# Second mixer's rounds: the low parts of the split weights, subtracted on GpSimd instead of VectorE

## The chip, the cores and the metric

The kernel runs on one core of a Trainium2 chip. The metric is the device time of one execution in microseconds, the median of three runs. The engines are TensorE (PE in the profile), VectorE (DVE), ScalarE (ACT), GpSimd (POOL) and SyncE (SP), which issues most of the transfers. Each has its own queue of instructions, worked off in order; they meet through semaphores.

## What is computed

Two transformer blocks, one after the other, on 512 tokens of 1024 channels, in float32. The change lies in the second block, in its two mixers. Cut to what matters:

```python
pl = modulate(rmsnorm(x, norm1_w), sh1, sc1) @ w_in          # 512 latent tokens
pc = modulate(rmsnorm(ctx, norm1_w), sh1c, sc1c) @ w_in      # 256 context tokens
# mLSTM mixer, 4 heads of 128: q, k = silu(dwconv2d(p[:, :1024])), v, output gate o, gates i and f
# HGRN mixer, 4 heads of 128: q, z forward, z backward, v, gate g; decays from lb and sigmoid(z)
ml = bidir(mlstm_scan, ...)      # head rmsnorm, times sigmoid(o)
hg = bidir(hgrn_scan, ...)       # head rmsnorm, times silu(g)
x = x + g1 * (concat([ml, hg]) @ w_out)
# then the convolutional feed-forward
```

`w_in` has 4624 columns. In the kernel a column block of 128 (one head of one of the projections) is one weight chunk of 128 x 1024: eight 128 x 128 tiles side by side.

## The kernel before

**Split products.** A product that has to be exact to nearly float32 is made of three: both operands are split into a high part, rounded to TensorE's faster format, and a low part, the rest. For a weight chunk ScalarE writes the high part (`mix_high`, L2328) into another place, and the low part is raw minus high, written over the raw chunk by VectorE (L3251):

```python
def mix_low(name):
    ve.wait_ge(hi_ready, SPLITS1 + SPLIT_AT[name] + 1)
    ve.tensor_tensor(low_of(name), half_ring[CHUNK_RAW[CHUNK_AT[name]]], value(high_of(name)), ALU.subtract)\
      .then_inc(split_ready, 1)
```

`project` on TensorE (L1613) waits for the high part and does 16 matmuls with it (L1620), then waits for the low part and does 8 more (L1625). In the text a *low* is one such subtraction, or what it gives.

**Rounds, steps and units.** The mixers run in four rounds (i = 0 to 3, one per head), each of 11 steps (n = 0 to 10). At step n TensorE first does *unit* n of the round (eight small matmuls, L1728; L1732 and L1738 for the wide ones): one level of the HGRN head's pairs of tokens. Seven of the 11 units need, from GpSimd, four subtractions of decay sums (`differences`, L1126 to L1129), then two exponentials on ScalarE (L2420, L2421), then products on VectorE (`decayed`, L2678 and L3383). Three pairs of buffers hold these (PLACES = 3), so `differences` for unit n+3 waits until TensorE has finished unit n. Between the units TensorE does the projections of the next head and the mLSTM of this one:

- step 0 and 1: `zf`, `zb` of the next head (in rounds 1 and 2), with the context part; step 3: `q`; step 4: `g` of this head; step 5: `mlq`; step 6: `mlk` with its context part; step 9: `mo` of this head.
- step 0 also the HGRN outputs of the head before (L1765), steps 5 to 7 the mLSTM's scores (L1789), steps 9 and 10 its outputs (L1806). In round 3 parts of the output projection (L1814) stand where the next head would.

VectorE's own queue has at step n: `decayed` for unit n+1, the low if there is one, `ml_divide` (L3441 to L3452, steps 0 and 10), the masked copy of unit n's result (`assemble`, L3398), which waits for TensorE's unit n, and then what the step has of gaps (L3419), sums (L3276), probabilities (`ml_probs`, L3428), heads (L3471, L3474). Step 10 ends with the depthwise convolution of the next head (`ml_convolve`: scaling L3338, 18 taps L3340).

The lows that the rounds hold are 21: `zb2`, `zb3` at step 1, `q1` to `q3` at step 2, `g0` to `g3` at step 4, `mlq1` to `mlq3` at step 5, `mlk1` to `mlk3` at step 6, `mo0` to `mo3` at step 8, `zf2`, `zf3` at step 10. Fifteen more are done before the rounds and aren't touched.

GpSimd's queue (L1148 to L1156) has in the rounds only `differences` for unit n+3 at step n, the two row-maximum transfers of the next head at step 5 (`row_max`, L1103) and the masks of the mLSTM's own blocks at step 8 (`mask_own`, L1140), which wait for `ml_probs`.

All these orders are written out by hand, engine by engine; nothing is moved by a scheduler.

Of the kernel before, what the change touches and what calls it, by code (L numbers as in the profile page):

```python
# [8 lines left out]
ALU = mybir.AluOpType  # L9
# [25 lines left out]
MH = 4  # L35
# [76 lines left out]
SPLITS1 = C0["mix"] - C0["merge"]  # L112
# [106 lines left out]
CHUNK_AT = {name: n for n, name in enumerate(MIX_CHUNKS)}  # L219
# [4 lines left out]
def chunk_places():  # L224

    raw, high, pairs = [], [], 0
    for n, name in enumerate(MIX_CHUNKS):
        if name in OUT_RAW:
            raw.append(OUT_RAW[name])
            high.append(None)  # L230
        elif n < EARLY:
            raw.append(n % WEIGHTS)
            high.append(None)
        else:
            x = 0 if name in (f"g{MH - 1}", f"mo{MH - 1}") else pairs % 2
            raw.append((0, 1)[x])
            high.append((3, 2)[x])
            pairs += 1
    return raw, high


CHUNK_RAW, CHUNK_HIGH = chunk_places()
SPLIT_AT = {name: n for n, name in enumerate(x for x in MIX_CHUNKS if x not in OUT_RAW)}
# [37 lines left out]
def two_block_program(nc, a, out):  # L281
    ctx = ExitStack()
    with ctx:
# [8 lines left out]
        def sem(name):  # L292
            return ctx.enter_context(nc.semaphore(name))
# [215 lines left out]
        half_ring = [ring[:, k // 2, k % 2 * DT * P:(k % 2 + 1) * DT * P] for k in range(WEIGHTS)]  # L509
# [91 lines left out]
        hi_ready, split_ready, split_used = sem("hi_ready"), sem("split_ready"), sem("split_used")  # L601
# [36 lines left out]
        for h in range(2):  # L638
# [8 lines left out]
            for k in range(2):  # L647
                n = ("re", "im")[(h + k) % 2]
# [17 lines left out]
        def value(part):  # L666

            return part.bitcast(F32)
# [20 lines left out]
        def finished(eng, *key):  # L689

            eng.wait_ge(acc_full, MIX_FULL[key])
# [26 lines left out]
        def high_of(name):  # L718

            n = CHUNK_AT[name]  # L720
            return early_hi[:, n % WEIGHTS] if n < EARLY else ring_r[:, CHUNK_HIGH[n]]

        def low_of(name):

            return ring_r[:, CHUNK_RAW[CHUNK_AT[name]]]
# [213 lines left out]
        def _(pool):  # L939
            step = Steps(pool, pool_step)  # L940

            def select(out, op, fill, base, pattern, mult):
                return pool.affine_select(out=out, in_=out, compare_op=op, fill=fill, base=base,
                                          pattern=pattern, channel_multiplier=mult)
# [153 lines left out]
            def row_max(i):  # L1098

                if i:  # L1100
                    pool.wait_ge(gap_ready, 2 * ST * i)
                for d in range(2):
                    pool.dma_start(cummax[:, d, :], m_scr[d, i, :].partition_broadcast(P)).then_inc(max_in, 16)  # L1103

            row_max(0)
            def differences(at):

                i, n = divmod(at, UNITS)
                if ORDER[n] >= DIAG:
                    return  # L1110
                m = LEVELS[ORDER[n]]
                pool.wait_ge(sums_ready, i + 1)
                if at >= PLACES:
                    finished(pool, "unit", at - PLACES, PARTS_OF[ORDER[(at - PLACES) % UNITS]] - 1)

                def split(x):
                    return x.rearrange("p (a b t m) -> p a b t m", a=TT, t=2, m=m)

                def upto(d, inclusive):

                    return sums_v[:, i % 2, d, CT:ST, inclusive:inclusive + P].rearrange("p a (b t m) -> p a b t m", t=2, m=m)

                k_, q_ = split(key_places[at % PLACES]), split(query_places[at % PLACES])
                half = [P, TT, P // (2 * m), m]
                mid_f, mid_b = (upto(d, 0)[:, :, :, 1, 0:1].to_broadcast(half) for d in range(2))
                pool.tensor_tensor(k_[:, :, :, 1], upto(1, 0)[:, :, :, 1], mid_b, ALU.subtract)  # L1126
                pool.tensor_tensor(k_[:, :, :, 0], mid_f, upto(0, 1)[:, :, :, 0], ALU.subtract)
                pool.tensor_tensor(q_[:, :, :, 0], mid_b, upto(1, 0)[:, :, :, 0], ALU.subtract)
                pool.tensor_tensor(q_[:, :, :, 1], upto(0, 1)[:, :, :, 1], mid_f, ALU.subtract).then_inc(diff_ready, 1)  # L1129

            def mask_own(i):

                for n in range(2 * TT):
                    b, d = divmod(n, 2)
                    if d == 0:
                        pool.wait_ge(p_ready, ST * i + CT + b + 1)
                    else:
                        read(pool, "s", i, CT + b)
                    w = weight(d, CT + b, b)
                    pool.tensor_tensor(w, w, causal[:, d], ALU.mult).then_inc(p_masked, 1)  # L1140
# [4 lines left out]
            for d, sign_ in enumerate((1, -1)):  # L1145
                step(pool.memset(causal[:, d], 1.0))
                step(select(causal[:, d], ALU.is_ge, 0.0, 0, [[sign_, P]], -sign_))
            for i in range(MH):  # L1148
                for n in range(UNITS):
                    if UNITS * i + n + PLACES < STEPS:  # L1150
                        differences(UNITS * i + n + PLACES)
                    if n == 5 and i + 1 < MH:
                        row_max(i + 1)
                    if n == 8:
                        mask_own(i)
# [1518 lines left out]
        def _(ve):  # L2674
# [198 lines left out]
            g = gsig.rearrange("p t n -> p (t n)")  # L2873
# [13 lines left out]
            for k in range(2):  # L2887
# [9 lines left out]
                if k == 0:  # L2897
                    n = KVG * NCMP
# [7 lines left out]
            n = CHUNKS - 1  # L2906
# [159 lines left out]
            n = C0["merge"]  # L3066
# [102 lines left out]
            for h in range(2):  # L3169
                n, q, t = C0[f"up1_{h}"], SPLIT0[f"up1_{h}"], T0[f"up1_{h}"]  # L3170
# [12 lines left out]
                n, q, t = C0[f"down1_{h}"], SPLIT0[f"down1_{h}"], T0[f"down1_{h}"]  # L3183
# [35 lines left out]
            n = NMOD * DT  # L3219
# [31 lines left out]
# [5 lines that stand above are left out]
# [10 lines left out]
            f, g, b = (x[0:MH] for x in (row_f, row_g, row_b))  # L3266
# [210 lines left out]
            def out_add(name, t):  # L3477

                finished(ve, name, t)
                if name == "A":  # L3480
                    ve.wait_ge(x_in, 16 * (TT + 3))
                else:
                    read(ve, "A", t)
                read_by(ve.scalar_tensor_tensor(x_back[t] if name == "A" else xT[:, t, :], mixed(name, t)[:],
                                                mod[:, 2 * DT + t, 0:1], x_back[t], ALU.mult, ALU.add), name, t)
# [15 lines left out]
            for i in range(MH):  # L3501
                more = i + 1 < MH
                for n, u in enumerate(ORDER):
                    if UNITS * i + n + 1 < STEPS:
                        decayed(UNITS * i + n + 1)
                    if n == 1 and i and more:
                        mix_low(f"zb{i + 1}")
                    if n in (2, 5, 6) and more:
                        mix_low(f"{('q', 'mlq', 'mlk')[(2, 5, 6).index(n)]}{i + 1}")
                    if n in (4, 8):  # L3510
                        mix_low(f"{('g', 'mo')[n // 8]}{i}")
                    if n == 0 and i:
                        ml_divide(i - 1, 1)
                    if n == 10:
                        ml_divide(i, 0)
                    if u <= DIAG:
                        assemble(i, u)
                    if n in (1, 2):
                        ml_gaps(i, n - 1)
                    if n == 3 and more:  # L3520
                        decay_rates(i + 1)
                    if n == 5 and more:
                        decay_sums(i + 1)
                    if n in (1, 2, 3, 4, 6, 7) and not more:
                        out_add("A", n - 1 if n < 5 else n - 2)
                    if n == 6 and i:
                        tails(i - 1)
                    if 6 <= n <= 8:
                        for s in range(2 * (n - 6), 2 * (n - 6) + 2):
                            ml_probs(i, s)  # L3530
                    if n == 7 and not more:
                        for t in range(6, DT):
                            out_add("A", t)
                    if n == 8 and i:
                        heads_out(i - 1)
                    if n == 10 and i + 2 < MH:
                        mix_low(f"zf{i + 2}")
                    if n == 10 and more:
                        ml_convolve(i + 1)
            ml_divide(MH - 1, 1)  # L3540
# [95 lines left out]
```

## Time and profile before

| | us |
|---|---|
| median of three runs | 1871.69 (1871.32 to 1872.26) |
| profiled execution, its own time | 1873.64 |
| its span, first to last instruction | 1871.9 |
| TensorE busy | 1733.9 (93%) |
| VectorE busy | 1176.7 (63%) |
| ScalarE busy | 730.2 (39%) |
| GpSimd busy | 461.1 (25%) |
| the four rounds, 1086.2 to 1450.2 | 364.0 |

Times in the profile count from the span's start. TensorE is busy for nearly all of the span, but its busy time holds stretches at half clock, and the average hides where it stops. Of a row in the order of time one reads start, duration, engine, line, operation, what is written from what, the shape, and in brackets how long the engine had stood idle before and what ended that. A row with x2 or more holds several instructions that follow each other.

### The profile page before, as it was taken

The page shows a single profiled execution, that of the slowest core. Times are in us where ns is not written, and L with a number is a line of the kernel's source. Part 1 is how long each engine was busy: PE and PEld are TensorE (multiplying, and loading weights), DVE is VectorE, ACT ScalarE, POOL GpSimd, SP SyncE. Part 2 cuts the span into 40 slices and gives each one's busy share as a digit, 9 for nine tenths or more (in the row PEclk, how much of TensorE's full clock was granted, in tenths as well). Part 3 has the DMA queues.
Part 4 walks back from the last instruction along what each step waited for, and adds up shares of the span by engine and source line. Part 5 has one row for each costly group of instructions (what it writes and reads, how often), then busy time and mean ns, then how long its engine had stood idle before and what let it go on. Part 6 is the DMA issues. An engine that isn't in the chain of part 4 may idle for free.

```text
span 1871.9 us, 21559 instructions
## 1 busy us (share of the span) xinstructions
PE 1733.9 (93%) x7645; PEld 1321.3 (71%) x7645; DVE 1176.7 (63%) x2193; ACT 730.2 (39%) x1176; POOL 461.1 (25%) x448
## 2 busy tenths in 40 slices
PE   7998898999989999999998988988898899999996
PEld 3446654588867888888757766877756488888885
DVE  5968653344447755775655377576774587777776
ACT  3154556433443311331253272735361433333224
POOL 2732200030020100110000122221320066656552
PEclk9998799999999999999999999998999999999999
DMA  5264200143333554454303211111311323322311
GB/s 148 68 126 113 76 4 1 45 130 88 108 102 136 184 174 135 161 186 147 123 13 91 57 45 34 53 38 34 102 46 34 101 90 113 113 91 85 118 46 45
DMA packets 185537, 168.69 MB, mean 90 GB/s; under 512 B 17639, under 2 KB 168867, under 8 KB 185051
## 3 DMA queue, kind: packets, MB, share of 16 engines
q1 hardware_dynamic: 173083, 128.19, 22.4%
q0 software_dynamic: 11808, 39.29, 7.1%
q8 instruction: 49, 0.80, 0.2%
q14 instruction: 37, 0.30, 0.1%
q10 hardware_dynamic: 560, 0.12, 0.0%
HBM read 155.83 MB, written 6.31 MB: 87 GB/s over the span
## 4 chain that ended last, share of the span: by engine, by line
PE 71%; DVE 14%; ACT 8%; issue 4%; DMA 1%; POOL 1%; POOLq 0%; DVEq 0%; SPq 0%; ACTq 0%
PE bank L1509 27%; PE bank L1928 18%; PE bank L1620 3%; DVE arena L2678 2%; PE bank L1302 2%; PE bank L1814 2%; DVE arena L3340 2%; PE bank L1669 2%; PE bank L1462 2%; PE bank L1448 2%; PE bank L1625 1%; PE bank L1404 1%; PE bank L1806 1%; DVE arena L3428 1%; PE bank L1660 1%
## 5 line engine op out<-in xcount | busy, mean ns | idle before, releaser
L3582 DVE SCALAR_TENSOR_TENSOR arena<-bank,ffn_taps,arena 128x441 f32<-128x441 f32 (+2 forms) x352 | 220.2, 686 | 79.3 <-ACT arena L2638 79.3
L3049 DVE TENSOR_TENSOR w_lo<-ring,w_hi 128x2048 fp32r<-128x2048 f32 x52 | 119.2, 2292 | 117.0 <-ACT w_hi L2213 113.2
L1509 PE MATMUL bank<-h_lo,w_hi 128*128 128x512 f32 x448 | 176.6, 394 | 3.2 <-DVE w_lo L3049 1.8
L2213 ACT CAST w_hi<-ring 128x2048 fp32r<-128x2048 f32 x52 | 99.2, 1907 | 176.4 <-PE bank L1509 176.4
L1509 PE MATMUL bank<-hT_hi,w_hi 128*128 128x512 f32 x384 | 153.5, 400 | 6.5 <-DVE h_lo L3135 5.8
L1160 POOL TENSOR_TENSOR w_lo<-ring,w_hi 128x2048 fp32r<-128x2048 f32 x21 | 99.7, 4745 | 168.9 <-ACT w_hi L2611 168.9
L1509 PE MATMUL bank<-act_hi,w_hi 128*128 128x512 f32 x352 | 137.9, 392 | 0.2
L1509 PE MATMUL bank<-act_lo,w_hi 128*128 128x512 f32 x352 | 131.8, 389 | 0.0
L1928 PE MATMUL bank<-hT_hi,w_hi 128*128 128x512 f32 x336 | 130.8, 389 | 0.3 <-POOL w_lo L1160 0.3
L1928 PE MATMUL bank<-h_lo,w_hi 128*128 128x512 f32 x336 | 130.7, 389 | 0.0
L1928 PE MATMUL bank<-hT_hi,w_lo 128*128 128x512 f32 x336 | 130.7, 389 | 0.0
L1078 POOL DMA_DIRECT2D arena<-in_w_mod x48 | 36.1, 752 | 327.3 <-DVE rstd L3163 323.9
L3163 DVE SCALAR_TENSOR_TENSOR rstd<-arena,silu_c,rstd 128x256 f32<-128x256 f32 x224 | 101.3, 482 | 4.3
L1509 PE MATMUL bank<-hT_hi,w_lo 128*128 128x512 f32 x256 | 101.5, 396 | 0.0
L1509 PEld LDWEIGHTS bank<-h_lo,w_hi 128*128 128x128 f32 x448 | 85.3, 190 | 20.5 <-issue 3.5
L1509 PE MATMUL bank<-act_hi,w_lo 128*128 128x512 f32 x256 | 99.7, 390 | 0.0
L1509 PEld LDWEIGHTS bank<-hT_hi,w_hi 128*128 128x128 f32 x384 | 73.1, 190 | 24.3 <-issue 6.7
L2638 ACT ACTIVATE arena<-bank,ffn_taps 128x512 f32<-128x512 f32 x44 | 30.1, 686 | 119.7 <-PE bank L1928 113.4
L1509 PEld LDWEIGHTS bank<-act_hi,w_hi 128*128 128x128 f32 x352 | 66.1, 188 | 13.9 <-issue 0.4
L1509 PEld LDWEIGHTS bank<-act_lo,w_hi 128*128 128x128 f32 x352 | 66.1, 188 | 13.5
L1509 PE MATMUL bank<-h_lo,w_lo 128*128 128x512 f32 x192 | 74.7, 389 | 0.0
L1928 PE MATMUL bank<-act_hi 128*128 128x512 f32 x176 | 69.3, 394 | 5.8 <-DVE xT L3567 4.9
(577 smaller groups left out, 4037.5 us busy)
## 6 DMA issues: line engine op xcount, KB each, us to landing
ring<-in_w_up SPq DMA_DIRECT2D x76, 512.0 KB, 4.6
arena<-in_w_mod POOLq DMA_DIRECT2D x48, 512.0 KB, 4.2
ring<-in_w_in SPq DMA_DIRECT2D x72, 256.0 KB, 3.2
ring<-in_w_down SPq DMA_DIRECT2D x32, 512.0 KB, 4.2
ring<-in_w_in SPq DMA_DIRECT2D x30, 512.0 KB, 3.9
arena<-in_w_down SPq DMA_DIRECT2D x22, 512.0 KB, 4.4
ring<-in_w_out SPq DMA_DIRECT2D x8, 512.0 KB, 3.8
ring<-in_w_out SPq DMA_DIRECT2D x16, 256.0 KB, 3.1
```

What stands on the lines that cost most here:

```text
L1160: pool.tensor_tensor(w_lo[:, j % 2, :], ring[:, j % 2, :], value(w_hi[:, j % 2, :]), ALU.subtract)\
L1302: ins = pe.matmul(acc[t % BANKS][:], w[:, k, m * P:(m + 1) * P], hT[:, k, :], start=k == 0, stop=k == DT - 1)
L1448: ins = pe.matmul(o[:, 0:T - b * P], kk[:, m, g, b * P:(b + 1) * P], q_ext[g][:, h % HPG, b * P:], start=True, stop=True)
L1462: ins = pe.matmul(o[:, b * P:], v_cols(m, b, h), probT[:, s % 4, 0:T - b * P], start=False, stop=h % 2 == 1 and j == PARTS - 1)
L1509: ins = pe.matmul(out, u[:, n % SLOTS, cols], v[:, k, :], start=start and k == w[0][0] and m == 0, stop=stop and k == w[-1][0] and m == 2)
L1620: ins = pe.matmul(o, hi[:, k, :], src[v][k][:, 0:n], start=k + v == 0, stop=False)
L1669: ins = pe.matmul(o[n][:], tokens(b, k, v), hi[:, k % 2, :], start=k + v == 0, stop=False)
L1928: ins = pe.matmul(out, u[:, at:at + P], v[:, k, :], start=n == 0 and m == 0, stop=n == len(tiles) - 1 and m == 2)
L2213: sc.copy(w_hi[:, n % SLOTS, :], ring[:, n % SLOTS, :]).then_inc(hi_ready, 1)
L3049: ve.tensor_tensor(w_lo[:, n % SLOTS, :], ring[:, n % SLOTS, :], value(w_hi[:, n % SLOTS, :]), ALU.subtract)\
L3163: ins = ve.scalar_tensor_tensor(total, w, by, total, ALU.mult, ALU.add)
L3582: return ve.scalar_tensor_tensor(o[:, ys, xs], x[:, yt, xt], ffn_taps[:, at:at + 1], o[:, ys, xs], ALU.mult, ALU.add)
```

## The change

VectorE's 21 calls of `mix_low` in the rounds go; a `mix_low` of the same operands is written for GpSimd, and called at the same steps of its own loop, each after that step's `differences` and ahead of `row_max` and `mask_own`. It waits, besides the high part, until all earlier lows are done, so that `split_ready` counts them in order; VectorE's last low is then `zb1`, ahead of the rounds.

```diff
+            def mix_low(name):
+
+                pool.wait_ge(hi_ready, SPLITS1 + SPLIT_AT[name] + 1)
+                pool.wait_ge(split_ready, SPLITS1 + SPLIT_AT[name])
+                pool.tensor_tensor(low_of(name), half_ring[CHUNK_RAW[CHUNK_AT[name]]], value(high_of(name)), ALU.subtract)\
+                    .then_inc(split_ready, 1)
+
             for i in range(MH):
+                more = i + 1 < MH
                 for n in range(UNITS):
                     if UNITS * i + n + PLACES < STEPS:
                         differences(UNITS * i + n + PLACES)
+                    if n == 1 and i and more:
+                        mix_low(f"zb{i + 1}")
+                    if n in (2, 5, 6) and more:
+                        mix_low(f"{('q', 'mlq', 'mlk')[(2, 5, 6).index(n)]}{i + 1}")
+                    if n in (4, 8):
+                        mix_low(f"{('g', 'mo')[n // 8]}{i}")
+                    if n == 10 and i + 2 < MH:
+                        mix_low(f"zf{i + 2}")
                     if n == 5 and i + 1 < MH:
                         row_max(i + 1)
                     if n == 8:
                         mask_own(i)
...
                 for n, u in enumerate(ORDER):
                     if UNITS * i + n + 1 < STEPS:
                         decayed(UNITS * i + n + 1)
-                    if n == 1 and i and more:
-                        mix_low(f"zb{i + 1}")
-                    if n in (2, 5, 6) and more:
-                        mix_low(f"{('q', 'mlq', 'mlk')[(2, 5, 6).index(n)]}{i + 1}")
-                    if n in (4, 8):
-                        mix_low(f"{('g', 'mo')[n // 8]}{i}")
...
-                    if n == 10 and i + 2 < MH:
-                        mix_low(f"zf{i + 2}")
```

GpSimd, steps 4 and 5 of a round (here round 0), as a piece of the difference; `sq`, `root`, `dist` and `arena` are the buffers of the differences, `ring_r` and `ring` hold the weights:

```order
 L1126 TENSOR_TENSOR sq<-arena 128x64x4 [waits acc_full,sums_ready]
 L1127 TENSOR_TENSOR sq<-arena 128x64x4
 L1128 TENSOR_TENSOR root<-arena 128x64x4
 L1129 TENSOR_TENSOR root<-arena 128x64x4
+L1152 TENSOR_TENSOR ring_r<-ring,ring_r 128x1024 [waits split_ready,hi_ready]
 L1126 TENSOR_TENSOR dist<-arena 128x128x2 [waits acc_full,sums_ready]
 L1127 TENSOR_TENSOR dist<-arena 128x128x2
 L1128 TENSOR_TENSOR arena<-arena 128x128x2
 L1129 TENSOR_TENSOR arena<-arena 128x128x2
+L1152 TENSOR_TENSOR ring_r<-ring,ring_r 128x1024 [waits split_ready,hi_ready]
 L1103 DMA arena<-m_scr 128x512 [waits gap_ready]
 L1103 DMA arena<-m_scr 128x512
```

The lows of `g0` and `mlq1` come in behind four differences each, whose first waits on `acc_full` for TensorE's unit of that step.

VectorE, end of step 10 of round 0, before: divide, masked copy, low of `zf2`, scaling for the convolution:

```order
L3452 SCALAR_TENSOR_TENSOR arena<-bank,arena 128x128
L3396 MEMSET tick 128x1 [waits acc_out2,acc_full]
L3398 COPY_PREDICATED arena<-same,bank 128x512
L3254 TENSOR_TENSOR ring_r<-ring,ring_r 128x1024 [waits hi_ready]
L3338 TENSOR_SCALAR arena<-arena,vec 128x512 [waits acc_out3,bank_out4]
L3338 TENSOR_SCALAR arena<-arena,vec 128x512
```

and now (the lines have moved on by 16):

```order
L3468 SCALAR_TENSOR_TENSOR arena<-bank,arena 128x128
L3412 MEMSET tick 128x1 [waits acc_out2,acc_full]
L3414 COPY_PREDICATED arena<-same,bank 128x512
L3354 TENSOR_SCALAR arena<-arena,vec 128x512 [waits acc_out3,bank_out4]
L3354 TENSOR_SCALAR arena<-arena,vec 128x512
```

The scaling follows the masked copy directly.

GpSimd, step 4 of round 3, as a piece of the difference:

```order
 L1128 TENSOR_TENSOR root<-arena 128x64x4
 L1129 TENSOR_TENSOR root<-arena 128x64x4
+L1152 TENSOR_TENSOR ring_r<-ring,ring_r 128x1024 [waits split_ready,hi_ready]
 L1126 TENSOR_TENSOR dist<-arena 128x128x2 [waits acc_full,sums_ready]
 L1127 TENSOR_TENSOR dist<-arena 128x128x2
```

The low of `g3` comes in behind the differences of that step, where on VectorE it had none ahead of it.

## Rows read from the trace of the kernel before

**Rows 1.** Stretches, sum over four rounds: length, then busy time (instructions) of each engine

```profile
sum 364.00, PE 315.95 PEld 249.93 DVE 240.99 ACT 174.79 POOL 93.29; mean PE 78.99 PEld 62.48 DVE 60.25 ACT 43.70 POOL 23.32
```

**Rows 2.** Waits of 1090 to 1450: us in total, times, longest

```profile
PE bank L1620 <- DVE arena L3452: 12.8, 2, 6.4
```

**Rows 3.** Chain that ended last, 1090 to 1450: start, us, what

```profile
1123.73 1.14 DVE ring_r L3254
...
1336.08 1.14 DVE ring_r L3254
```

**Rows 4.** Groups of instructions: count, busy us, mean ns, idle before

```profile
L3254 DVE TENSOR_TENSOR ring_r<-ring,ring_r 128x1024 fp32r<-128x1024 f32 x21 | 26.3, 1255 | 16.8 <-ACT ring_r L2328 16.8
L1066 POOL TENSOR_TENSOR arena<-arena 128x1024 f32<-128x1024 f32 x1 | 2.4, 2387 | 107.3 <-ACT arena L2280 107.3
```

**Rows 5.** In order of time, TensorE and GpSimd, round 1, step 5

```profile
1210.24 0.47 PE L1620 MATMUL bank<-hT_hi,ring_r 128*128 128x512 f32 x1 [0.19 <-ACT ring_r L2328]
...
1213.99 0.84 PE L1625 MATMUL bank<-hT_hi,ring_r 128*128 128x512 f32 x3
...
1210.20 1.63 POOL L1126 TENSOR_TENSOR sq<-arena 128x256 f32<-128x256 f32 x1 [7.91 <-PE bank L1728]
...
1212.94 0.61 POOL L1129 TENSOR_TENSOR root<-arena 128x256 f32<-128x256 f32 x1
```

**Rows 6.** In order of time, TensorE and GpSimd, round 3, step 4

```profile
1390.91 0.84 PE L1625 MATMUL bank<-hT_hi,ring_r 128*128 128x512 f32 x3
...
1389.37 0.83 POOL L1129 TENSOR_TENSOR root<-arena 128x256 f32<-128x256 f32 x1
```

**Rows 7.** In order of time, TensorE and GpSimd, round 1, step 1

```profile
1187.66 1.10 PE L1625 MATMUL bank<-hc_hi,ring_r 128*128 128x256 f32 x8
...
1184.60 0.82 POOL L1129 TENSOR_TENSOR root<-arena 128x256 f32<-128x256 f32 x1
```

**Rows 8.** In order of time, TensorE: first high matmuls of `g0`, `mlq1`, `g1`

```profile
1106.49 0.47 PE L1620 MATMUL bank<-hT_hi,ring_r 128*128 128x512 f32 x1 [0.20 <-ACT ring_r L2328]
...
1114.87 0.47 PE L1620 MATMUL bank<-hT_hi,ring_r 128*128 128x512 f32 x1 [1.80 <-ACT ring_r L2328]
...
1201.86 0.47 PE L1620 MATMUL bank<-hT_hi,ring_r 128*128 128x512 f32 x1 [2.28 <-ACT ring_r L2328]
```

**Rows 9.** VectorE in order of time, early stage; GpSimd's group alone, 500 to 520

```profile
49.48 3.10 DVE L2678 TENSOR_TENSOR arena<-arena 128x512 f32<-128x512 f32 x2
...
L1066 POOL TENSOR_TENSOR arena<-arena 128x512 f32<-128x512 f32 x1 | 1.3, 1295 | 0.1
```

**Rows 10.** In order of time, round 0, steps 2 and 3: TensorE, GpSimd, VectorE

```profile
1095.35 3.75 PE L1732 MATMUL bank<-root,sq 128*128 128x256 f32 x8 [6.22 <-DVE root L3383]
...
1093.49 0.82 POOL L1129 TENSOR_TENSOR arena<-arena 128x256 f32<-128x256 f32 x1
...
1094.52 0.68 DVE L3383 SCALAR_TENSOR_TENSOR root<-root,arena 128x512 f32<-128x512 f32 x1
1095.12 1.21 DVE L3254 TENSOR_TENSOR ring_r<-ring,ring_r 128x1024 fp32r<-128x1024 f32 x1
```

**Rows 11.** In order of time, VectorE, step 10 of rounds 1 and 2

```profile
1253.83 0.73 DVE L3398 COPY_PREDICATED arena<-same,bank 128x512 f32<-128x512 uint8 x1
...
1257.06 10.57 DVE L3340 SCALAR_TENSOR_TENSOR arena<-arena,vec 128x441 f32<-128x441 f32 x18
...
1352.07 0.73 DVE L3398 COPY_PREDICATED arena<-same,bank 128x512 f32<-128x512 uint8 x1
...
1354.12 2.24 DVE L3340 SCALAR_TENSOR_TENSOR arena<-arena,vec 128x441 f32<-128x441 f32 x4
```

**Rows 12.** In order of time, VectorE and TensorE, round 3, step 8

```profile
1424.33 0.72 DVE L3398 COPY_PREDICATED arena<-same,bank 128x512 f32<-128x512 uint8 x1
...
1422.55 1.06 PE L1728 MATMUL bank<-arena,dist 128*128 128x128 f32 x8
```

**Rows 13.** Stretch of `mo1`'s high matmuls: length, busy (count), PEclk, DMA share, GB/s

```profile
1240.40:1246.00 5.60, 5.52 (x16) 4.06 (x16) 0.70 0.35 94
```

## The prediction

> **What bounds the kernel now.** I read the table of stretches first. Over the four rounds TensorE works 316.0 of 364.0 us, VectorE 241.0, GpSimd 93.3 [rows 1]. A microsecond taken off VectorE or put on GpSimd therefore has no price of its own. It counts only where TensorE stands still, and TensorE stands still for 48.0 us here. The list of waits says for what: the longest entry is VectorE's `ml_divide`, 12.8 us in two waits [rows 2]. Both lie at the opening of a round, where VectorE comes out of a long depthwise convolution. Then I read the chain of work that ended last. Seven of the 21 subtractions stand on it, 8.3 us together; the first and the last are shown [rows 3]. That looks like 8.3 us to be had, but the chain names only who came last at each step. So I looked at the rows around each kind of low: when TensorE asks for it, and what GpSimd can deliver by then.
>
> **Prices.** The change takes 21 subtractions of 1.255 us (26.3 us) off VectorE. GpSimd has done no 1024-wide float32 subtraction in the rounds; the nearest row is its 1024-wide two-input operation in another stage, 2.387 us [rows 4]. I take that: 21 times is 50.1 us, which GpSimd has room for.
>
> **The place in GpSimd's queue** is the first term. A low of step n now stands behind the four instructions of `differences` for unit n+3, and the first of those waits until TensorE has finished unit n. TensorE itself goes on after unit n with the 16 high matmuls and then asks for the low.
>
> Step 5, `mlq2`: the high matmuls start at 1210.24 and the low is asked for at 1213.99. GpSimd is released at 1210.20; its four differences end at 1213.55 [rows 5]. The first of them took 1.63 us because VectorE's own low ran beside it; without that low it takes about what the others take, and four starts 0.57 us apart end at 1212.55. Add 2.39 for the low and 0.1 for the signal: 1215.0, so TensorE stands 1.0 us. Rounds 1 and 2: **+2.0**.
>
> Step 4, `g3`: the differences end at 1390.20, an instruction of VectorE's then in hand adds up to 0.3, the low ends at 1392.9; it is asked for at 1390.91 [rows 6]. **+2.0** (1.7 without the 0.3).
>
> Step 1, `zb2` and `zb3`: differences end at 1185.42, the low near 1187.95, asked for at 1187.66 [rows 7]. 0.3 in each of two rounds: **+0.6**.
>
> Nothing at the others. `q2` and `q3` come some 0.3 late, but TensorE next waits 2.28 us for ScalarE's copy of `g1` [rows 8], which swallows it; that wait also lets the lows of `g1` and `g2` arrive in time. `mlk` is asked for only after 32 matmuls, and `mo` has no differences ahead of it in its step. Who waits behind a low on GpSimd: the row-maximum DMAs of step 5 and `mask_own` of step 8. The first are used a round later; the second has finished waiting for VectorE by then. If that cover fails, each costs the length of one low, 2.4 us.
>
> **Two engines at one memory** is the second term. In an early stage VectorE and GpSimd run 512-wide operations at once. Two of VectorE's took 3.10 us, 1.55 for one turn of each engine [rows 9]. Alone, VectorE starts the next instruction 0.60 us after a 512-wide one (1094.52 to 1095.12) [rows 10], and GpSimd's takes 1.295 [rows 9]. So they take turns, and GpSimd's turn is 0.95 us, its duration less 0.35. For a low I get a turn of 2.387 - 0.35 = 2.04 us, in which a VectorE instruction with its inputs in SBUF stands still.
>
> The Trainium skill (page "SBUF — State Buffer", section "SBUF: two separate sides") says that whichever of the two starts first holds the shared port pair for the whole instruction, the other blocking fully. The turns here agree with the blocking; their length is 0.35 us short of the whole instruction. By the Trainium skill's page each low in a critical place costs 2.39 us, and the sum below would be 9.1 us in place of 8.1.
>
> This bites in three places. Round 0, step 2: GpSimd's last difference is issued at 1093.49 and ends at 1094.31. The low of `q1` stands right behind it, and its turn comes before VectorE's instruction issued at 1094.52 [rows 10]. TensorE has waited 6.22 us for exactly that instruction. +2.0 on TensorE at 1095.35. From there round 0 runs on: the high matmuls of `g0` (only 0.20 us of wait ahead of them [rows 8]) move from 1106.49 to 1108.5; GpSimd starts with them, as at `mlq2` [rows 5], and needs 2.35 + 2.39 + 0.1 = 4.84 us; TensorE asks after 3.75. So 1.1 more, 3.1 in all. `mlq1` has a wait of 1.80 us for ScalarE ahead of it [rows 8], which swallows about 1.6 and leaves 1.5. Then its low is late by 1.0, as in round 1. Round 0 keeps **+2.5**.
>
> `zf2` and `zf3`, step 10: VectorE's way from the masked copy to the convolution was 1253.83 to 1257.06 with a low, 3.23 us, and 1352.07 to 1354.12 without one, 2.05 us [rows 11]. Taking the low off gives 1.18 back. GpSimd's low, however, follows its differences just as the convolution's scaling starts, and takes one turn of 2.04. Net +0.86, and this goes whole into the 12.8 us that TensorE waits. Twice: **+1.7**. This is where the seven pieces of the chain mislead: five of the seven lead to a VectorE instruction that waits for TensorE anyway, and the two that don't are these.
>
> One gain is sure: `mo3`. VectorE's copy at 1424.33 came right behind the low, while the unit it waits for was finished at 1423.61 [rows 12]. **-0.7**, since what VectorE does next is what TensorE waits for. In rounds 1 and 2 the same copy waits for TensorE's unit, so nothing.
>
> Sum: 2.0 + 2.0 + 0.6 + 2.5 + 1.7 - 0.7 = **+8.1 us**. The profiled execution took 1873.64, so 1881.7; the median run is 1.95 us faster than that one, so 1879.8 us for the median.
>
> **Rivals.**
> *No turns to wait for* (a longer GpSimd instruction lets VectorE through, or VectorE's instruction gets in first at the three places). Then `q1` costs nothing, `mlq1` is 0.4 late, the convolution gains 1.18 twice, `g3` is 1.7 late: 0.4 - 2.4 + 2.0 + 1.7 + 0.6 - 0.7 = +1.6, or 1873.3. For it: these are 1024-wide and no row has one beside such work. Against it: every 256- and 512-wide pair in the trace takes turns.
>
> *Faster: the lows are in time.* If GpSimd needs less than 3.79 - 2.35 - 0.1 = 1.34 us for a low (from its start at 1210.20 to TensorE's asking at 1213.99 [rows 5]), no matmul waits for it, and a turn costs the convolution less than it gains. Then 1.18 twice and 0.7 come off, 3.1 us or 1868.6; the bound is all seven pieces of the chain, 1863.4. The only row at this width says 2.387, and it would have to be off by nearly half.
>
> *Slower still: the clock.* After a stop, TensorE's granted clock was 0.70 over 16 high matmuls, which took 5.52 us [rows 13] where round 1's `mlq2` took 3.75 from first high to first low [rows 5]: part of them ran at 1.2 in place of 2.4 GHz. The change makes four or five new stops of 1 to 2 us. If four of them bring this on, 4 x 1.6 = +6.4, or 1886.2. Against it: the 1.80 us stop before `mlq1` left the matmuls behind it at full speed. Stops that shorten could also give such a dip back.
>
> **How the numbers follow.** Forecast as summed, 1876 to 1884: 0.58. Clock: 0.12. No turns: 0.18. In time: 0.12. The prediction is that of the first, 1879.8. The range reaches down over the second rival's neighbour, no turns, to 1872.0, and up past the clock's to 1887.5; it leaves out the gain. A measurement of this kernel can tell about 0.2% (3.7 us) from no change. Below 1867.9 lies most of the gain's case: faster 0.12. Within 0.2%, up to 1875.4, lies the case without turns: 0.18. The other two are slower: 0.70.
>
> **What would show it.** In the profile of the changed kernel GpSimd should have 21 operations of about 2.4 us, and TensorE new waits of 1 to 2 us for them ahead of low matmuls at `mlq1` to `mlq3`, `g0` and `g3`. The wait ahead of unit 3 of round 0 should grow from 6.2 to about 8.2, and the way from masked copy to convolution from 3.2 to about 4.1 in rounds 0 and 1. If that way shrinks to 2.1 instead, the turns are wrong and the time is near 1873. If the low matmuls wait for nobody, the order on GpSimd is not what I read, and the kernel is faster.

## The result, and the profile after

The changed kernel took 1877.17 us (median of 18 executions), the kernel before 1871.68 (18): ratio 1.0030, 95% interval 1.0022 to 1.0038, so 5.5 us slower. The forecast was 1879.8, or 8.1 slower. The profiled execution took 1880.06, its span is 1878.3. In a later set one execution of before took 4572.28 us; the ratios leave it out.

The sum of the stretches over the four rounds (length, then busy time of each engine), to be read against [rows 1]:

```profile
sum 368.60, PE 312.13 PEld 245.66 DVE 252.39 ACT 175.00 POOL 142.34; mean PE 78.03 PEld 61.41 DVE 63.10 ACT 43.75 POOL 35.58
```

GpSimd has 49 us more, as it should. But VectorE, which lost 26.3 us of work, has 11 us *more*: time in which its instructions stand still for GpSimd counts as busy. TensorE stands still for 56.5 us instead of 48.0. The group of the lows (lines above 1145 have moved on by 16):

```profile
L1152 POOL TENSOR_TENSOR ring_r<-ring,ring_r 128x1024 fp32r<-128x1024 f32 x21 | 52.6, 2506 | 2.6 <-ACT ring_r L2344 2.2
```

2.506 us, where 2.387 was taken from [rows 4]. The list of waits, rounds only (us, times, longest), beside [rows 2]:

```profile
PE bank L1636 <- DVE arena L3468: 14.6, 2, 7.3
...
PE bank L1748 <- DVE root L3399: 8.4, 1, 8.4
...
PE bank L1641 <- POOL ring_r L1152: 7.0, 8, 2.2
```

The two waits for the divide have grown from 12.8 to 14.6, the one ahead of unit 3 of round 0 from 6.2 to 8.4, and the last entry is new: low matmuls that wait for GpSimd.

First the turns, at `q1` (GpSimd, VectorE, TensorE in order of time; before: [rows 10]):

```profile
1095.22 2.52 POOL L1152 TENSOR_TENSOR ring_r<-ring,ring_r 128x1024 fp32r<-128x1024 f32 x1
...
1095.46 2.83 DVE L3399 SCALAR_TENSOR_TENSOR root<-root,arena 128x512 f32<-128x512 f32 x1
...
1098.44 0.77 PE L1748 MATMUL bank<-root,sq 128*128 128x256 f32 x1 [8.38 <-DVE root L3399]
```

An instruction of 0.68 us takes 2.83, and TensorE waits for it. The same ahead of the convolution, round 0 (before, in round 1: [rows 11]):

```profile
1157.86 0.74 DVE L3414 COPY_PREDICATED arena<-same,bank 128x512 f32<-128x512 uint8 x1
...
1158.48 3.60 DVE L3354 TENSOR_SCALAR arena<-arena,vec 128x512 f32<-128x512 f32 x3
1162.01 10.57 DVE L3356 SCALAR_TENSOR_TENSOR arena<-arena,vec 128x441 f32<-128x441 f32 x18
...
1159.40 2.54 POOL L1152 TENSOR_TENSOR ring_r<-ring,ring_r 128x1024 fp32r<-128x1024 f32 x1
```

From masked copy to convolution it is 4.15 us. Then the queue, at `mlq2` (before: [rows 5]):

```profile
1216.04 0.62 POOL L1126 TENSOR_TENSOR sq<-arena 128x256 f32<-128x256 f32 x1 [3.43 <-PE bank L1744]
...
1218.33 2.39 POOL L1152 TENSOR_TENSOR ring_r<-ring,ring_r 128x1024 fp32r<-128x1024 f32 x1
...
1216.07 0.47 PE L1636 MATMUL bank<-hT_hi,ring_r 128*128 128x512 f32 x1 [0.18 <-ACT ring_r L2344]
...
1220.77 1.45 PE L1641 MATMUL bank<-hT_hi,ring_r 128*128 128x512 f32 x5 [0.79 <-POOL ring_r L1152]
```

The high part is there at 1216.07, but GpSimd does four differences first.

### The profile page after: what moved, and what is told of

It is laid out like the page before. It is cut to its first block, busy times and chain, and to the rows that moved or that the text cites. A ratio compares the mean times of both kernels' runs of the same rounds, so it can differ in the third digit from the quotient of the medians.

```text
span 1878.3 us, 21580 instructions
## 1 busy us (share of the span) xinstructions
PE 1729.3 (92%) x7645; PEld 1315.6 (70%) x7645; DVE 1187.3 (63%) x2172; ACT 730.2 (39%) x1176; POOL 509.9 (27%) x469
## 4 chain that ended last, share of the span: by engine, by line
PE 69%; DVE 15%; ACT 7%; issue 4%; POOL 2%; DMA 2%; POOLq 0%; DVEq 0%; SPq 0%; ACTq 0%
PE bank L1525 27%; PE bank L1944 18%; PE bank L1636 3%; DVE arena L2694 2%; PE bank L1830 2%; DVE arena L3356 2%; PE bank L1478 2%; PE bank L1641 2%; PE bank L1464 2%; PE bank L1318 2%; PE bank L1420 1%; PE bank L1685 1%; PE bank L1822 1%; DVE arena L3292 1%; DMA ring<-in_w_in 1%
```

## Experiments

TensorE's program is the same in all kernels, so every matmul of one trace has its partner in another. In the table *idle* is the sum, over the rounds, of the differences in idle time ahead of each matmul against the first profile of before, *work* that of the rest, the matmuls' own time (half-clock stretches make it longer). The column *before* has the median of the kernel before in the same set of runs. The ratio and its interval are taken over the executions of both; it is not the quotient of the two medians (for zf_back that would be 1.0013).

| kernel | median, us (runs) | before | ratio (95%) | idle | work |
|---|---|---|---|---|---|
| changed, first | 1877.17 (18) | 1871.68 | 1.0030 (1.0022 to 1.0038) | +8.4 | -3.9 |
| after2 | 1875.48 (11) | 1871.44 | 1.0022 (1.0013 to 1.0031) | +7.9 | -5.3 |
| zf_back | 1873.90 (12) | 1871.55 | 1.0028 (1.0013 to 1.0044) | +7.0 | -7.9 |
| q1_back | 1873.51 (11) | 1871.44 | 1.0014 (1.0003 to 1.0025) | +5.3 | -5.9 |
| halves | 1889.07 (5) | 1871.55 | 1.0097 (1.0082 to 1.0112) | +11.0 | -4.4 |
| g_mlq_ahead | 1869.17 (11) | 1872.33 | 0.9985 (0.9974 to 0.9997) | +1.6 | -2.5 |
| ahead | 1869.78 (12) | 1871.55 | 0.9993 (0.9985 to 1.0002) | +0.5 | -2.9 |
| ahead_q1 | 1869.80 (12) | 1871.55 | 0.9991 (0.9982 to 1.0000) | +3.3 | -3.7 |
| ahead_zb | 1865.71 (11) | 1871.44 | 0.9968 (0.9957 to 0.9979) | -3.4 | -6.0 |
| six | 1865.34 (6) | 1871.44 | 0.9961 (0.9949 to 0.9974) | -2.0 | -5.5 |
| before2 | 1873.54 (8) | 1872.33 | 1.0003 (0.9992 to 1.0015) | +0.8 | -2.9 |

The last row is the unaltered kernel before, and shows what one profile can't tell. Its idle time differs from the first profile's by one wait, that of `g0`'s high matmuls for ScalarE (1.10 us instead of 0.20), behind high matmuls of `q1` that ran 0.9 us shorter: what TensorE gains by a faster clock it can lose again in the next wait. And its work is 2.9 us less with nothing changed, so of every other row's work up to 3 us may be no more than a slow first profile of before. Counted from before2, the changed kernel has +7.6 and +7.0 us of idle time and -0.9 and -2.3 of work.

### Turns: zf2, zf3 or q1 back on VectorE

VectorE's loop, zf_back and q1_back (each goes from GpSimd's loop; VectorE's `mix_low` waits for the earlier lows too, so that they are counted in order):

```diff
+                    if n == 10 and i + 2 < MH:
+                        mix_low(f"zf{i + 2}")
                     if n == 10 and more:
                         ml_convolve(i + 1)
```

```diff
                         decayed(UNITS * i + n + 1)
+                    if n == 2 and not i:
+                        mix_low("q1")
```

> The changed kernel with zf2 and zf3 back on VectorE, ahead of the convolution; 19 lows on GpSimd. Theory (a GpSimd turn of 2.1 us in the scaling costs more than the 1.2 us low): the way from the masked copy to the convolution goes from 4.15 back to 3.2 us, the two waits for the divide from 7.3 to 6.4 us each, time 1.9 us below the changed kernel: 1875 to 1876. Rival (the way is longer for another reason, or the gain is lost elsewhere): way or time as in the changed kernel, 1877; were the low simply off VectorE's path, the time would rise by 2.4 us to 1879.5.

> The changed kernel with q1 alone back on VectorE; 20 lows on GpSimd behind the differences. Theory: TensorE's wait ahead of unit 3 of round 0 is 6.2 us again (8.4); the wait for g0's low stays at 1.2 to 1.7 us and is swallowed by the wait of 1.8 us for ScalarE ahead of mlq1; the low of mlq1 still comes 1.2 late. TensorE's idle time in the rounds 1.5 to 2.1 us below the changed kernel's, so 1875 to 1876. Rival (what q1 adds is swallowed ahead of mlq1 anyway): idle within 0.5 us of the changed kernel's, 1877.

Waits of zf_back, then of q1_back:

```profile
PE bank L1634 <- DVE arena L3467: 12.7, 2, 6.4
```

```profile
PE bank L1636 <- DVE arena L3469: 14.6, 2, 7.3
...
PE bank L1748 <- DVE root L3400: 6.2, 1, 6.2
...
PE bank L1641 <- POOL ring_r L1152: 3.5, 6, 1.7
```

In zf_back the two waits for the divide are what they were before, in q1_back the one ahead of unit 3; the other stays as in the changed kernel each time. So a low that runs beside VectorE there costs more than VectorE's own low did. zf_back's idle time is 0.9 to 1.4 us below the changed kernel's, where 1.9 were expected, since `g1`'s low came 0.43 late in it (and `g3`'s 2.20, against 1.67 in after2). q1_back saves 2.6 to 3.2, more than expected: without the delay at `q1`, `g0`'s high matmuls wait for ScalarE again (1.01 us), and the lows of `g0` and `mlq1`, both expected to stay late, come in time (six waits for GpSimd are left, of eight). Both medians lie below the 1875 to 1876 that was expected. The time of zf_back says less than its waits: its executions spread from 1870.8 us at a mean granted clock of 0.970 to 1883.0 at 0.964.

### Turns: one instruction or its half

```diff
-                pool.tensor_tensor(low, raw, high, ALU.subtract).then_inc(split_ready, 1)
+                for h in range(2):
+                    c = slice(h * 512, (h + 1) * 512)
+                    ins = pool.tensor_tensor(low[:, c], raw[:, c], high[:, c], ALU.subtract)
+                ins.then_inc(split_ready, 1)
```

(operands shortened)

> The changed kernel with each low on GpSimd as two subtractions of 512 columns. Theory (turns: VectorE waits out one instruction of GpSimd, then comes in): VectorE's instruction ahead of unit 3 of round 0 loses one half only, about 1.0 us instead of 2.15, so TensorE's wait there is 7.2 to 7.4 us instead of 8.4; the scaling ahead of the convolution still meets both halves, way 4.1 to 4.4 us. The low as a whole takes 2.5 to 2.7 us alone, so the waits of the low matmuls stay or grow by 0.1 to 0.2 each. Time 1876 to 1878.5. Rival (both engines only share the memory's rate, so it is the work that counts, not the instruction): the wait ahead of unit 3 stays at 8.2 to 8.6 us.

```profile
1092.16 3.12 POOL L1154 TENSOR_TENSOR ring_r<-ring,ring_r 128x512 fp32r<-128x512 f32 x2
...
1092.40 1.75 DVE L3402 SCALAR_TENSOR_TENSOR root<-root,arena 128x512 f32<-128x512 f32 x1
...
1094.29 1.19 PE L1751 MATMUL bank<-root,sq 128*128 128x256 f32 x2 [7.29 <-DVE root L3402]
```

VectorE's instruction loses 1.07 us instead of 2.15, although GpSimd has the same work: it waits out one instruction, not a share of the memory's rate (the first half ended at 1093.60, and VectorE's last 0.68 us begin at 1093.47). Ahead of the convolution the expectation failed: the way from the masked copy is 3.07 us instead of 4.1 to 4.4, since the second half comes only with the first taps and slows those; the two waits for the divide, 7.25 and 7.27, are nearly those of the changed kernel. Idle rose to 11.0 instead of staying at 8.4: twelve low matmuls wait for the longer pair now, 11.9 us. The time missed its range by far, and idle explains only 2.6 us of it: the profiled execution took 1878.1 at a mean clock of 0.970, the other four 1887.7 to 1889.5 at 0.965. Where they lost it, no trace shows.

### The queue: lows ahead of the differences

g_mlq_ahead does this for steps 4 and 5 alone, ahead for all 21:

```diff
+                    if n == 5 and more:
+                        mix_low(f"mlq{i + 1}")
+                    if n == 4:
+                        mix_low(f"g{i}")
                     if UNITS * i + n + PLACES < STEPS:
                         differences(UNITS * i + n + PLACES)
```

> The changed kernel with only the lows of steps 4 and 5 (g0 to g3, mlq1 to mlq3) moved ahead of the differences of their step; q1, zf2, zf3 and the others stay behind. Theory (queue term and turn term are separate): TensorE's waits for the lows of g0 (1.7 us), mlq1 (1.2), mlq2 (0.8), g2 (0.5) and g3 (1.7 to 2.2) go; those of the turns stay: 8.4 us ahead of unit 3 of round 0, 7.3 us twice ahead of zf's high matmuls. TensorE's idle time in the rounds 1.5 to 2.5 us above the kernel before (7.9 and 8.4 in the two profiles of the changed kernel), time 1870 to 1872.5. Rival (the waits move on: what is delayed behind the low, the differences and the row-maximum transfers, now stops TensorE): idle 4 us or more above before, time 1874 or more.

> All 21 lows stay on GpSimd, but each stands ahead of the differences of its step instead of behind them. Theory (place in the queue, and turns): the high part is there 1.4 us or more before the differences' release or at it, so a low of 2.5 us ends a microsecond before TensorE asks; the 18 us that the list of waits gives to the low matmuls for GpSimd go to nearly nothing. The turn of a low then falls into a time in which VectorE waits for TensorE, so the way from the masked copy to the convolution is 2.1 to 2.4 us (4.15 in the changed kernel, 3.2 before). Only q1 still stretches VectorE's instruction ahead of unit 3 of round 0: a wait of 7.5 to 8 us there (8.4; 6.2 before), which the wait before mlq1 swallows. TensorE's idle time in the rounds 2 to 3.5 us below the kernel before, time 1868 to 1870. Rival (what counts is that a low lasts 2.5 us on GpSimd in place of 1.25, wherever it stands): the waits stay within a third of what they are, time 1876 to 1878. Second rival (the delayed differences become the late ones): new waits of TensorE for VectorE's products ahead of units, 1872 to 1876.

Waits of g_mlq_ahead:

```profile
PE bank L1640 <- DVE arena L3472: 14.7, 2, 7.3
...
PE bank L1645 <- POOL ring_r L1152: 0.6, 3, 0.2
```

Of 7.0 us 0.6 are left, for `zb2`, `zb3` and `mlk1`, which stayed behind; the turns stay; nothing else becomes late. Idle +1.6, as expected; the median, 1869.17, is below the range. So it is the place, not the 2.5 us, and the two terms are separate.

In ahead the entry for GpSimd is gone altogether (the 18 us of the expectation are the matmuls' 7.0 and, for the same stops, the weight loads' 11.0). The median, 1869.78, lies in the range, but by luck: idle is 0.5 us above before and not 2 to 3.5 below, the ratio can't be told from 1, and the waits for the divide did not shrink:

```profile
PE bank L1636 <- DVE arena L3468: 13.9, 2, 7.1
```

although the convolution began 1.78 and 2.04 us after the masked copy. What took it away is the low of `zb2`, which now also comes early (GpSimd, VectorE):

```profile
1164.54 5.82 POOL L1152 TENSOR_TENSOR ring_r<-ring,ring_r 128x1024 fp32r<-128x1024 f32 x1 [9.10 <-ACT ring_r L2344]
...
1168.34 2.04 DVE L3459 SCALAR_TENSOR_TENSOR arena<-arena 128x4 f32<-128x4 f32 x1
```

Issued among the taps, it ended at 1170.36, and an instruction of four columns in the divide, for which TensorE waits, stood still behind it. Also unexpected: the wait ahead of unit 3 of round 0 fell to 4.55 us instead of rising to 7.5 or more. `q1` waited there for its high part with the differences behind it, so VectorE's products ahead of unit 3 ran without GpSimd beside them. Most of the gain is spent at once: `g0`'s high matmuls wait 2.8 us for ScalarE.

### ahead with q1, or with zb, on VectorE; only six on GpSimd

ahead_q1 is ahead with the diff of q1_back. ahead_zb gives `zb` to VectorE in the same way:

```diff
+                    if n == 1 and i and more:
+                        mix_low(f"zb{i + 1}")
```

six leaves only this in GpSimd's loop, and the other lows where they were before:

```diff
+                    if n == 8:
+                        mix_low(f"mo{i}")
+                    if n == 10 and i + 2 < MH:
+                        mix_low(f"zf{i + 2}")
                     if UNITS * i + n + PLACES < STEPS:
                         differences(UNITS * i + n + PLACES)
```

> As the run before, with q1, which shares its time with the instruction that TensorE waits for in round 0, given back to VectorE. Theory: the wait ahead of unit 3 of round 0 is 6.2 us as in the kernel before; the wait of 1.8 us ahead of mlq1 is back, so the time is only 0 to 0.5 us below that of the run before: 1867.5 to 1870. Rival (the 2 us at q1 reach the end): 1.5 to 2 us below the run before.

ahead_q1 is as fast as ahead, as expected, but the idle times don't say why. The wait ahead of unit 3 is again 6.2 us and the one ahead of `mlq1` 1.8; with the one ahead of `g0` the three are 8.9 us, 7.5 in ahead and 8.2 in before. Of the 1.7 us at unit 3 only 0.3 is thus swallowed by waits; but `g0`'s high matmuls, behind the long wait of ahead, ran 1.6 us longer there. (1.6 more of idle time is a wait for ScalarE ahead of `mlq2`, after a `g1` that ran 1.6 shorter at full clock.)

> 19 lows on GpSimd ahead of the differences of their step; zb2 and zb3 back on VectorE, as in the kernel before. In the run ahead the convolution began 1.4 us earlier than before, yet TensorE's two waits for the divide grew to 6.8 and 7.1 us: the low of zb2, issued at 1164.54, ran until 1170.36, and VectorE's 4-column instruction of the divide, issued at 1168.34, took 2.04 us instead of 0.16. Theory (that turn ate the gain): without it the 4-column instruction takes 0.16 us again, the two waits are 4.9 to 5.3 us each, 3.7 us less than in ahead together; time 1.5 to 3.7 us below ahead: 1866 to 1868.5. Rival (the gain of an earlier convolution is swallowed by something else, such as units that come later): waits of 6.2 us or more, time 1869 to 1870.

> Only six lows go to GpSimd, ahead of the differences of their step: zf2, zf3 and mo0 to mo3; the other 15 stay on VectorE. Theory (only what stands between TensorE's end and TensorE's next start counts: the low ahead of the convolution, and mo3): the same gain as with 19 lows, waits for the divide of 4.9 to 5.3 us, the wait ahead of mo3's high matmuls 2.1 instead of 2.8, time within 1 us of ahead_zb: 1866.5 to 1869. Rival (the 13 other lows also held VectorE up, as the chain says): 1 to 4 us slower than ahead_zb.

The waits for the divide, ahead_zb and six:

```profile
PE bank L1634 <- DVE arena L3467: 10.2, 2, 5.2
```

```profile
PE bank L1632 <- DVE arena L3465: 10.2, 2, 5.2
```

The four-column instruction of round 0 in ahead_zb:

```profile
1168.86 0.16 DVE L3458 SCALAR_TENSOR_TENSOR arena<-arena 128x4 f32<-128x4 f32 x1
```

12.8 before, 10.2 now, in both: 2.6 us. With `mo3` (0.67) that makes 3.2; the other waits add up to -0.2 in ahead_zb and +1.2 in six (0.8 of it the wait ahead of `g0` that before2 has too), and moving 13 more lows adds nothing that can be told. `mo0` to `mo2` give nothing either: the wait ahead of `mo1`'s high matmuls is 2.16 us in every kernel. Both kernels beat before, by 5.7 and 6.1 us, and are faster than was expected. The idle time accounts for 2.0 to 3.4 of that, 2.9 to 4.3 if counted from before2; the rest goes with a higher mean granted clock, whose cause the next part leaves open.

### The clock

> The changed kernel once more, unaltered, for a second profile and for the clock. In the first profile TensorE stood idle 8.4 us longer over the rounds than before and its matmuls ran 3.9 us shorter, since fewer of them fell into half-clock stretches; the medians differed by 5.5. Theory (the clock gives part of the stops back): idle again 8.0 to 8.8 us above before, mean clock again 0.0005 to 0.0015 above that of the runs of before in this call, medians 5 to 7 us apart. Rival (the clock of the first profile was chance): mean clocks equal, medians 8 to 9 us apart.

> The kernel before once more, unaltered, for a second profile. Both profiles of the changed kernel lack three stretches at half clock that the first profile of before had, at mo1 (1240), g2 (1302) and in the output projection (1376), 5.4 us together. Theory (they belong to this kernel's stops, not to that one execution): at least two of the three are there again, and TensorE's waits agree with the first profile to 0.1 us each. Rival (chance of one execution): at most one of them.

`g2`'s high matmuls up to its first low, and the output projection at step 2 of round 3, in stretches (length, busy time of PE, PEld, DVE, ACT, POOL with counts, granted clock, DMA share, GB/s): before, then its second profile, then the changed kernel, then its second:

```profile
1301.71:1307.05 5.34, 5.34 (x17) 4.21 (x17) 3.92 (x7) 5.32 (x15) 0.22 (x1) 0.68 0.35 98
1374.79:1381.22 6.43, 6.43 (x9) 2.68 (x9) 5.54 (x15) 6.42 (x16) 0.00 (x0) 0.54 0.25 82
```

```profile
1299.62:1304.94 5.32, 5.32 (x17) 4.25 (x17) 3.93 (x7) 5.30 (x15) 0.23 (x1) 0.68 0.38 99
1372.66:1379.25 6.59, 6.59 (x9) 2.74 (x9) 5.54 (x15) 6.58 (x16) 0.00 (x0) 0.53 0.24 80
```

```profile
1308.00:1312.33 4.33, 3.88 (x16) 2.90 (x16) 3.79 (x6) 4.31 (x15) 4.28 (x3) 1.00 0.45 121
1381.30:1384.86 3.56, 3.54 (x8) 1.63 (x9) 3.56 (x11) 3.55 (x8) 0.00 (x0) 1.00 0.32 107
```

```profile
1305.76:1310.08 4.32, 3.87 (x16) 2.89 (x16) 3.78 (x6) 4.30 (x15) 4.27 (x3) 1.00 0.44 121
1379.09:1382.63 3.54, 3.54 (x8) 1.63 (x9) 3.54 (x12) 3.53 (x8) 0.00 (x0) 1.00 0.31 104
```

Both stretches ran partly at 1.2 GHz in before and wholly at 2.4 in the changed kernel: 1.0 us (a wait of 0.45 for the low included) and 2.9. The third candidate, `mo1`, was at full clock in before2, so it was chance. The other two follow the kernel: both are slow in before, before2, ahead, ahead_q1 and g_mlq_ahead, where no low of step 4 or 5 stands behind the differences on GpSimd, and both at full clock in the changed kernel, after2, zf_back, q1_back and halves, where these lows do. ahead_zb and six, where they don't either, stand between: `g2` slow, the output projection full in ahead_zb, half slow in six. With one execution to a profile that is a pattern, and no cause is shown. `g2`'s own late low does not bring the clock back; it follows from it: the low ended at 1312.28, and at the slow pace, 5.34 us from 1308.00, TensorE would have asked for it only at 1313.34. Nor is it the stop right ahead: `g2`'s wait for ScalarE is 1.9 us in the changed kernel and 2.5 in before, but 1.9 in g_mlq_ahead too, where the stretch is slow; and ahead of the output projection TensorE waits 3.21 us in either kernel. Other stretches change within one kernel: `mo3`'s high matmuls are slow by 1.6 us in the changed kernel and not in after2.

Of what was expected of after2, the idle time just missed (7.9), the mean clock is 0.0025 above that of before, more than the range, and the medians are 4.0 apart, less than it. before2 did as expected but for the one wait named above.

In the executions, 0.001 more of mean granted clock goes with 1.3 us less within one set of runs (least squares over all sets). The mean was 0.9663 to 0.9668 in the runs of before, set by set, and higher in all other kernels but halves (0.9660): 0.9677 and 0.9687 in the two sets of the changed kernel, 0.9684 to 0.9696 in the rest. So the mean clock of the executions does not follow the late lows; it is as high in kernels that have none. Taken to one clock by that slope, the mean times (for the first set against the runs of before of the next, since its own have no clocks) are 7.5 and 7.3 us above before in the changed kernel, 1.0 in ahead, 1.1 in g_mlq_ahead, and 2.1 and 2.8 below in ahead_zb and six. That is near the idle times, but not everywhere: ahead_q1, 3.3 by idle, is 0.9.

## Why the prediction was right, and where it was off

The step it rested on, sums of TensorE's new idle time, against the two profiles of the changed kernel:

| term | forecast | first | second |
|---|---|---|---|
| `q1`, ahead of unit 3 of round 0 | +2.0 | +2.15 | +2.15 |
| `g0`: high, low | 0, +1.1 | -0.20, +1.69 | -0.20, +1.69 |
| `mlq1`: high, low | -1.6, +1.0 | -1.80, +1.21 | -1.80, +1.20 |
| `zf2`, `zf3` | +1.7 | +0.93, +0.94 | +0.91, +0.93 |
| `zb2`, `zb3` | +0.6 | +0.22, +0.24 | +0.23, +0.24 |
| `mlq2` | +1.0 | +0.79 | +0.82 |
| `mlq3` | +1.0 | +0.90 | +0.90 |
| `g1`; `g2` high, low | 0 | -0.36; -0.58, +0.46 | -0.36; -0.57, +0.45 |
| `g3` | +2.0 | +2.21 | +1.67 |
| `mo3` | -0.7 | -0.67 | -0.67 |
| sum, with smaller ones | +8.1 | +8.4 | +7.9 |

**The queue** is right, and g_mlq_ahead shows it alone. `g3` came out at 1.67 and 2.21 where 1.7 and 2.0 were named, as VectorE's instruction in hand fell. Two places were off. `g0`'s low was 1.69 late and not 1.1: its differences began 0.4 after the high matmuls (1109.19 against 1108.80), were slowed by VectorE's products and the low took 2.53. And `mlq3`'s 0.9 stands ahead of its *high* matmuls: `g2`'s low, which was given nothing, came 0.46 late, and with `g2` at full clock ScalarE's copy for `mlq3` was then the late one. The size is right by chance.

**The turns** are right at all three places (8.38 where 8.2 was forecast; 4.15 where 4.1 was), and halves shows that an instruction is the unit. The Trainium skill (page "SBUF — State Buffer", section "SBUF: two separate sides") lets whichever of the two starts first hold the port pair that they share for its whole instruction. At `q1` the low ended at 1097.74 and VectorE's instruction, 0.68 long, at 1098.29, so it was held up until 0.13 before the low's end. The trace agrees with the page to that. The working took 0.35 off the low's duration, which is right to 0.02: here 0.37 came off, 0.24 because VectorE's instruction was issued that much after the low (1095.46 against 1095.22), and the 0.13. The loss was 2.15 and not 2.04 because the low took 2.52 instead of 2.387.

**The gain** at `mo3` came as forecast, 0.67 us. TensorE, first high matmul, before and now:

```profile
1427.33 0.50 PE L1620 MATMUL bank<-hT_hi,ring_r 128*128 128x512 f32 x1 [2.78 <-DVE arena L3471]
```

```profile
1432.84 0.50 PE L1636 MATMUL bank<-hT_hi,ring_r 128*128 128x512 f32 x1 [2.11 <-DVE arena L3487]
```

**In time** fell for this kernel (2.5 us, eight waits), but ahead shows that it fails by the place in the queue alone: the same lows, moved ahead of the differences, make no low matmul wait. The sum named for it, -3.1, is what ahead_zb and six reach at its own places, 2.6 at the divide and 0.67 at `mo3`.

**The clock** is what the forecast left out. It was a rival only, with four new stops each bringing a slow stretch, +6.4. None of that came; two stretches were at full clock instead, and the forecast had no term for that although the text allowed for it in a clause. With +7.9 to +8.4 of idle time, as forecast, the medians are only 5.5 and 4.0 apart. Of the 3 to 4 us between, the higher mean clock (0.0009 and 0.0025 above before's) makes 1.2 and 3.2 by the slope above; how much the change itself brings, and by what, is open, since before's own two profiles differ by 2.9 us of work.

## What to carry over

An instruction moved to an idle engine costs by its place in that engine's queue: first ask what stands ahead of it, and whether that waits for the very engine that will wait for the moved one. Then look at what the other engine does in those microseconds if the two hold each other up: here the same subtraction was free, or cost 2 us, by whether TensorE was waiting for VectorE at that moment. Of the 21 lows, of which the chain named seven, three gained anything, `zf2`, `zf3` and `mo3`: those between TensorE's last result and its next start. And take a second profile of the kernel before: without it, 3 us of chance would have counted for the change.

## What the runs showed of the hardware

GpSimd does not always get its turn. In ahead the low issued at 1164.54 lasted 5.82 us instead of 2.36. Estimated from these, it stood still for 3.5 us behind VectorE's back-to-back taps and products with all inputs in SBUF, and ran from 1168.0, when VectorE came to a copy out of PSUM, TensorE's result memory (1168.08); in round 1 the same, 6.03 us for a low, 3.7 of them standing still. At `q1`, and ahead of the convolution in the changed kernel, where GpSimd's differences had run beside VectorE just before, the low was through in 2.52 and 2.54 us. What decides that was not tried.
